# Attention inner loop: PSUM banks shared as two for scores and three for transposed probabilities, in place of three and two

### What does this kernel compute?

```python
s = einsum('bnqhgd,bnkhd->bnhgqk', qb, kb) * dh ** -0.5
s = where(mask, s, -inf)
p = softmax(s)                      # with a sink column in the sliding-window branch
o = einsum('bnhgqk,bnkhd->bnqhgd', p, vb)
```

### What does the change do?

Scores go to banks 0 and 1 in turn, transposed probabilities to banks 2, 3 and 4 in turn. The scores of unit s now wait for the exponential of unit s-2 in place of s-3; the transposes of unit u wait for the copy of unit u-3 in place of u-2. Nothing that is computed changes, nor the order of instructions on any engine.

```diff
@@ ScalarE
-                    nc.scalar.activation(pr[s % 4][:, 0:n], bank[s % 3][:, 0:n], ACT.Exp,
+                    nc.scalar.activation(pr[s % 4][:, 0:n], bank[s % 2][:, 0:n], ACT.Exp,
                                          bias=nmax[:, s:s + 1], accum_out=rsum[:, s:s + 1])\
...
-                    nc.scalar.activation(pt[u % 3][:, 0:n], bank[3][:, 0:n], ACT.Copy).then_inc(S("pt_done0"), 1)
+                    nc.scalar.activation(pt[u % 3][:, 0:n], bank[2 + u % 3][:, 0:n], ACT.Copy).then_inc(S("pt_done0"), 1)
@@ VectorE
-                        link(V.tensor_reduce(nmax[:, s:s + 1], bank[s % 3][:, 0:n], X_AXIS, ALU.max, negate=True))
+                        link(V.tensor_reduce(nmax[:, s:s + 1], bank[s % 2][:, 0:n], X_AXIS, ALU.max, negate=True))
...
-                    V.tensor_copy(pt[u % 3][:, 0:n], bank[4][:, 0:n]).then_inc(S("pt_done1"), 1)
+                    V.tensor_copy(pt[u % 3][:, 0:n], bank[2 + u % 3][:, 0:n]).then_inc(S("pt_done1"), 1)
@@ TensorE, scores
-                if s >= 3:
-                    pe.wait_ge(S("exp_done"), s - 2)
+                if s >= 2:
+                    pe.wait_ge(S("exp_done"), s - 1)
...
-                    nc.tensor.matmul(bank[s % 3][:, 0:n], q, kT[:, K_OF[br], k0:k0 + n], start=True, stop=False)
+                    nc.tensor.matmul(bank[s % 2][:, 0:n], q, kT[:, K_OF[br], k0:k0 + n], start=True, stop=False)
@@ TensorE, transposes
-                    if u >= 2:
-                        pe.wait_ge(S(f"pt_done{u % 2}"), u // 2)
+                    if u >= 3:
+                        pe.wait_ge(S(f"pt_done{(u - 3) % 2}"), (u - 3) // 2 + 1)
                     for kb in range(n // P):
-                        t = nc.tensor.transpose(bank[3 + u % 2][:, kb * P:(kb + 1) * P],
+                        t = nc.tensor.transpose(bank[2 + u % 3][:, kb * P:(kb + 1) * P],
                                                 pr[u % 4][:, kb * P:(kb + 1) * P], ident)
```

More of the change, by code:

```diff
@@ L1093, in _ @@
                     else:
-                        V.tensor_reduce(nmax[:, s:s + 1], bank[s % 3][:, 0:n], X_AXIS, ALU.max, negate=True)\
+                        V.tensor_reduce(nmax[:, s:s + 1], bank[s % 2][:, 0:n], X_AXIS, ALU.max, negate=True)\
                          .then_inc(S("max_done"), 1)
@@ L1534, in query_keys @@
                     for x, kk in enumerate((k_hi[g], k_lo[g])):
-                        nc.tensor.matmul(bank[s % 3][:, 0:n], q, kk[:, K_OF[br] - 2, k0:k0 + n], start=(x == 0), stop=False)
+                        nc.tensor.matmul(bank[s % 2][:, 0:n], q, kk[:, K_OF[br] - 2, k0:k0 + n], start=(x == 0), stop=False)
                 else:
-                    nc.tensor.matmul(bank[s % 3][:, 0:n], q, kT[:, K_OF[br], k0:k0 + n], start=True, stop=False)
+                    nc.tensor.matmul(bank[s % 2][:, 0:n], q, kT[:, K_OF[br], k0:k0 + n], start=True, stop=False)
                 mw = n if br == SWA else P
-                nc.tensor.matmul(bank[s % 3][:, n - mw:n], ident_b, mask_b[:, 2 * P - mw:2 * P],
+                nc.tensor.matmul(bank[s % 2][:, n - mw:n], ident_b, mask_b[:, 2 * P - mw:2 * P],
                                  start=False, stop=True).then_inc(S("s_done"), 1)
```

### Where does the old version spend its time?

How to read it: one execution, slowest core, us unless ns; L and a number is a source line. 1 busy time by engine, 2 the same in 40 slices (tenths; PEclk the granted TensorE clock), 3 DMA queues, 4 the chain that set the end, 5 groups by cost and what they waited for, 6 DMA issues and landing times.

```text
span 1539.6 us, 22571 instructions
## 1 busy us (share of the span) xinstructions
PE 1513.7 (98%) x8471; PEld 1344.6 (87%) x8471; DVE 1222.3 (79%) x2269; ACT 621.3 (40%) x1039; POOL 515.7 (33%) x341
## 2 busy tenths in 40 slices
PE   9999999999999999999999999999999999999997
PEld 6877888788989999999888888999999999999996
DVE  5556886439999999984686777988888889888885
ACT  6226665242222346563343333333333333333334
POOL 0012100154655720002111111555555556555521
PEclk9999999999999999999999999999999999999999
DMA  7311003133323648989888989999999999999961
GB/s 309 143 55 56 1 1 125 63 125 129 113 76 92 174 153 320 344 305 367 301 304 295 312 292 339 364 364 368 362 361 370 364 369 365 359 374 355 362 245 65
DMA packets 148508, 378.85 MB, mean 246 GB/s; under 512 B 11792, under 2 KB 76688, under 8 KB 145456
## 3 DMA queue, kind: packets, MB, share of 16 engines
q1 hardware_dynamic: 100544, 202.01, 37.9%
q0 software_dynamic: 37200, 138.56, 24.4%
q10 hardware_dynamic: 10656, 36.85, 6.5%
HBM read 338.50 MB, written 38.86 MB: 245 GB/s over the span
## 4 chain that ended last, share of the span: by engine, by line
PE 70%; DVE 24%; DMA 2%; issue 2%; ACT 1%; SPq 0%; DVEq 0%; ACTq 0%
PE bank L1787 22%; PE bank L1695 15%; PE bank L1793 11%; PE bank L1702 7%; PE bank L1428 6%; PE bank L1627 2%; DVE oh L1327 2%; DVE gp L1335 2%; DVE gp L1332 2%; DVE oh L1330 2%; DVE cand L1265 1%; PE bank L1613 1%; DVE d_lo L1316 1%; PE bank L1537 1%; DMA w_raw<-wts 1%
## 5 line engine op out<-in xcount | busy, mean ns | idle before, releaser
L1695 PE MATMUL bank<-h_hi,d_hi 128*128 128x384 f32 x1024 | 349.3, 341 | 1.1 <-DVE h_lo L1181 1.1
L1695 PE MATMUL bank<-h_lo,d_hi 128*128 128x384 f32 x1024 | 345.0, 337 | 0.0
L546 POOL DMA_INDIRECT p_in<-rows,p_row x128 | 159.7, 1247 | 404.4 <-DVE p_dot L1354 186.5
L546 POOL DMA_INDIRECT p_in<-up,p_row x128 | 171.4, 1339 | 191.5 <-DVE p_dot L1354 96.8
L1702 PE MATMUL bank<-h_hi,d_lo 128*128 128x384 f32 x1024 | 200.1, 338 | 0.0
L1695 PEld LDWEIGHTS bank<-h_hi,d_hi 128*128 128x128 f32 x1024 | 192.5, 188 | 4.0 <-issue 1.3
L1695 PEld LDWEIGHTS bank<-h_lo,d_hi 128*128 128x128 f32 x1024 | 192.4, 188 | 3.2
L1787 PE MATMUL bank<-u_hi,w_hi_e 128*128 128x512 f32 x750 | 192.3, 392 | 0.7 <-DVE w_lo_e L1379 0.7
L1787 PE MATMUL bank<-u_hi,w_lo_e 128*128 128x512 f32 x750 | 191.0, 390 | 0.0
L1793 PE MATMUL bank<-u_lo,w_hi_e 128*128 128x512 f32 x750 | 190.8, 390 | 0.0
L1702 PEld LDWEIGHTS bank<-h_hi,d_lo 128*128 128x128 f32 x1024 | 180.9, 188 | 0.0
(11 more groups left out here) (275 smaller groups left out, 2419.5 us busy)
## 6 DMA issues: line engine op xcount, KB each, us to landing
d_raw<-down SPq DMA_DIRECT2D x128, 512.0 KB, 5.9
u_raw<-up SPq DMA_DIRECT2D x128, 512.0 KB
gates_dram<-ev ACTq DMA_DIRECT2D x12, 2048.0 KB, 6.9
g_e<-gates_dram SPq DMA_DIRECT2D x32, 768.0 KB, 9.8
w_raw<-wts SPq DMA_DIRECT2D x9, 2048.0 KB, 8.1
act_dram<-f_act ACTq DMA_DIRECT2D x59, 192.0 KB
a_e<-act_dram SPq DMA_DIRECT2D x59, 192.0 KB
xt<-x_in SPq DMA_DIRECT2D x2, 2048.0 KB, 11.2
```

The lines of the kernel that those rows point to most:

```text
L546: pool.indirect_dma_start(out=p_in[n % GR][:], out_offset=None, in_=rows if kind == "D" else up.rearrange("n p d -> (n p) d"), in_offset=b ...
L1695: nc.tensor.matmul(bank[6 + e % 2][:, 0:TD], d_hi[e % DH_R][:, k], h[:, k, 0:TD], start=(k == j == 0), stop=False)
```

### How long did it take before?

| what | value |
|---|---|
| time, median of 3 runs | 1543.82 us (1542.85 to 1545.41) |
| the profiled execution's own time | 1541.37 us |
| its span in the profile | 1539.6 us |
| TensorE matmul busy | 1513.7 us (98%) |
| VectorE busy | 1222.3 us (79%) |
| ScalarE busy | 621.3 us (40%) |
| scores matmuls (L1537), first to last start | 125.3 to 222.8 us |
| transposes of probabilities (L1613), first to last start | 125.3 to 256.5 us |

### Faster or slower?

New time over old: 1.0054, so slower.

| kernel | median of its runs | ratio to before, 95% interval | profiled execution |
|---|---|---|---|
| before, same chip | 1543.19 us (1542.03 to 1545.41, 5 runs) | | 1541.37 us, span 1539.6 us |
| changed | 1551.3 us (1550.34 to 1552.53, 5 runs) | 1.0054 [1.0043, 1.0065] | 1552.53 us, span 1550.7 us |

The change costs 8.1 us by the medians. The two profiled executions lie 11.1 us apart in span, because the one of before is among its fastest and the one of after is the slowest of its kernel; so the trace shows where the time goes, and the medians how much it is as a rule.

What follows compares the result with a forecast made beforehand. The prediction took TensorE to set the pace of the attention loop, busy nearly all the time. Its terms summed as +6 +1 -2 = +5 us, to 1549 us, with 1544 to 1557 us in 8 cases of 10.

Steps and rivals of the forecast that it cites:

- the shorter lead costs more than the third bank gives back: Attention loop: shorter lead of the scores adds +6 and +1 us, removed transpose waits return 2 us, net +5 us.
- each of the first 48 units loses 0.1 to 0.15 us: First two query blocks of the attention loop: delays of VectorE or ScalarE stop TensorE, 5 to 7 us in all.
- one pair of units whose exponential ended as the later scores started: Second query block: exponential ends at 175.11 us, scores two units later start then too, so the 1.2 us slack is gone.
- the third bank of probabilities gives back about 2 us: Attention loop: transposes waiting for copies cost 2.4 us behind VectorE and 1.1 behind ScalarE; at most 3.5 us returns, likely about 2.
- the third block loses about 1 us and the fourth nothing: Later query blocks: third loses perhaps 1 us where VectorE also splits weights; fourth has 1.8 us of slack, loses nothing.
- the delay reaches the end of the kernel in full: Behind the attention loop: TensorE goes on without a gap, so a later end of attention reaches the kernel's end in full.

### Why was the prediction right about the direction, short in the size, and wrong about the path?

The prediction was 1549 us, 1544 to 1557 us, with slower as the likeliest; measured were 1551.3 us, 8.1 us over the kernel before. The main cause: with two banks of scores in place of three, the scores wait in the first two query blocks for an exponential that comes too late, up to 1.67 us at a time, and behind two of these waits TensorE ran at half its clock, for 10.2 and 3.4 us.

**That the shorter lead costs more than the third bank gives back: right.** With two banks of scores and still two of probabilities the last of the 96 units was 10.8 us late, with three of probabilities 10.3 us in one trace and 12.3 us in another, which had one more stretch of low clock. With the old banks kept for the first 48 units and the new ones from there on, the last unit was 0.6 us late and the kernel took 1543.85 us against 1542.26 us: nearly all of the loss is made in the first two query blocks.

**That each of the first 48 units loses 0.1 to 0.15 us: this step failed.** It was read from one pair of units whose exponential ended as the later scores started. In the changed kernel that place lost 0.2 us once, and units 49 to 55 behind it lost nothing; units 32 to 39 lost nothing either. Nor was that pair a usual one: for units 41 to 45 of the kernel before the exponential ended 0.5 us ahead of the scores two units later (unit 43's at 169.87 us, unit 45's scores started at 170.43 us), so such units had slack even with two banks. A tight place paid once: in the changed kernel the maximum of that pair came 10.06 us later than before and the scores that need it 10.27 us later, so the exponential ended 0.2 us ahead of them and the next units were in time. What pays in full is a place where one engine is held longer than the whole slack: the start, where ScalarE loads the table of the exponential for 1.28 us, unit 40, where VectorE scales a finished group of heads for 2.1 us ahead of the maximum, and unit 16, where the same work of the first block costs TensorE an idle of 1.24 us. The first two holds were in the trace of before, and one pair of units was used in their stead. The third was not: an addition of VectorE that took 0.15 us before took 1.21 us once the delay had moved it on top of a GpSimd instruction, as it does in every trace where the two overlap. At unit 40 another instruction of VectorE grew from 0.41 to 1.09 us and adds 0.7 us to the hold. In the first block an even loss beside the jumps is not excluded; in the second, units 32 to 39 and 43 to 47 exclude it. That the two sums are alike, 5 to 7 us forecast and at most 6.8 us of waits in the kernel whose TensorE was kept busy while it waited, is luck of the estimate.

**What the prediction left out: the clock.** TensorE's granted clock stood at 1.00 all through this loop before, and at 0.5 for 10.2 and 3.4 us after the change, each time behind an idle of 1.6 to 1.7 us. With TensorE kept busy by matmuls that nobody reads while it waits, the clock stayed full and the last unit was 6.8 us late in place of 10.3 us, although every wait for an exponential was kept. So about a third of the loop's loss, 3.6 us or more, is low clock. By the medians of the two kernels on one chip it is 2.4 us (1549.64 against 1552.08 us), with intervals that overlap; its size for the whole kernel is therefore 2 to 4 us as an estimate from these two, and its presence rests on the traces. The Trainium skill's page "TensorE: Matmul & The Clock Gate", section "A second HAM failure mode: psum-queue depth-cycling", tells of a kernel that cycles through PSUM banks, where short idles of TensorE between groups of matmuls let the clock fall and rise again. The trace agrees in part: with fewer banks the clock fell twice in the loop where before it never did, but behind single idles of 1.67 and 1.63 us; idles of 0.2 us or more are no more frequent than before, only longer (8.9 us of idle in the loop in place of 6.1 us).

**That the third bank of probabilities gives back about 2 us: this term was too large.** No run shows that it gave anything. With two banks of scores and the old two of probabilities the loop was as late at unit 55 as in a trace of the changed kernel whose clock fell and rose at the same times (10.4 and 10.5 us). Against the other trace, 0.5 us apart, the difference comes where the low clock ended 0.7 us earlier. The transposes had waited 3.5 us for copies before; but with two banks of scores alone, and nothing else given, they waited only 0.4 us for one. The scores ahead of them in TensorE's queue wait first, for an exponential, and the copies end in that time. Removing a wait that another wait now covers is worth nothing.

**That the third block loses about 1 us and the fourth nothing: nearly right.** They lost 0.3 us and 0.2 us at full clock. In a second trace of the changed kernel, in which the clock fell once more behind unit 56, the third block lost 1.8 us.

**That the delay reaches the end of the kernel in full: right.** In the changed kernel's trace the last unit starts 10.6 us later and the span is 11.1 us longer; with the old banks kept for the first 48 units it is 0.6 and 0.7 us. Only the kernel with TensorE filled throughout lost more behind the loop, 2.0 us, and why is open.

**What stays open.** The medians of the two kernels that keep the old banks for the first 24 or 48 units lie 6.1 and 1.6 us over the kernel before, while their profiled executions show 4.5 and 0.6 us in the loop. The mean clock differs from run to run, from 0.992 to 0.998 in the kernel before itself as well, with times from 1541.78 to 1547.8 us; where in the unprofiled executions those stretches lie is not known.

### What carries over to other kernels?

Count the lead of a pipeline by its longest hold and not by its usual unit: look for the one table load or the one batch of side work in the queue of the engine that frees the buffer, and ask whether the buffers bridge it. A place that is only just tight pays once and then runs in time. A shift can also change how long an instruction takes: compare the durations of the same lines of VectorE and GpSimd before and after. When a change makes TensorE's idles longer (here from 1.34 to 1.67 us and from 0.57 to 1.63 us), look at the granted clock behind them too, and price the stretch by rows at the lower level.

### What was unexpected of the hardware?

The length of an idle does not settle alone whether the clock falls. At the start of this loop TensorE idles 1.34 us in the kernel before, and the clock stays at 1.00; it idles 1.67 us in the changed kernel and in the kernel with two banks of scores and two of probabilities, and 10.2 us at 0.5 follow in all three traces, beginning 0.4 us behind that idle in one and 1.4 to 1.5 us behind it in the others. An idle of 1.24 us at unit 16, and one of 1.64 us at 944.28 us in the kernel filled throughout, left the clock at 1.00. And at unit 56 both traces of the changed kernel have the same two idles, 0.80 and 0.24 us, and the clock fell in one and not in the other:

```profile
195.84 0.41 PE L1535 MATMUL bank<-k_hi,qp 128*128 128x384 f32 x1 [0.80 <-ACT pr L705]
197.94 0.44 PE L1535 MATMUL bank<-k_hi,qp 128*128 128x384 f32 x1 [0.24 <-ACT pr L705]
```

```profile
195.97 0.41 PE L1535 MATMUL bank<-k_hi,qp 128*128 128x384 f32 x1 [0.80 <-ACT pr L705]
198.06 0.69 PE L1535 MATMUL bank<-k_hi,qp 128*128 128x384 f32 x1 [0.24 <-ACT pr L705]
```

The first pair is of the trace at full clock (mean 1.00 from 196 to 200 us), the second of the trace with 0.76 there; the matmul behind the second idle takes 0.69 us in place of 0.44 us, and the two traces differ by 1.6 us at the last unit because of it. Of the six traces with an idle of 0.8 us there, the clock fell in two. Likewise all kernels, the one before among them, have one idle of 2.3 us far behind the loop, where TensorE waits for the expert scores (at 553.50 us before). It was followed by 3.4 us of low clock in one of the two traces of the changed kernel and in the one kernel that was filled only in its first 44 steps, and not in the kernel before. So one and the same wait costs more in some executions than in others, and a kernel with more long waits has more chances for it.
